# Transposed conditioning weights, a pipelined first projection and a new order of the fills in a hybrid decoder layer

**Profile.** One profiled execution on the slowest core, in us unless ns is written; L12 is line 12 of the kernel. 1 busy time (PEld: TensorE's weight loads), 2 busy tenths in 40 slices (PEclk: granted clock), 3 DMA queues, 4 the chain that ended last, 5 costly groups with the idle time before them and its releaser, 6 DMA issues.

```text
span 502.9 us, 10453 instructions; the slowest of 8 cores (499.2 to 502.9 us)
## 1 busy us (share of the span) xinstructions
PE 387.4 (77%) x3596; PEld 198.7 (40%) x3596; DVE 370.9 (74%) x513; ACT 354.6 (71%) x558; POOL 59.0 (12%) x76
## 2 busy tenths in 40 slices
PE   0024689959858995989979768778978888997994
PEld 0024334424323442334434323445555665543441
DVE  1586748486686878898889855689688897577776
ACT  3110578977978987586877797987778998755552
POOL 1022000000000010000000000024244544500000
PEclk9999999969979999799999999766789999998999
DMA  8999955050020256022180004400460000466796
GB/s 231 335 324 210 210 100 153 0 167 2 1 83 2 72 104 119 1 84 52 34 206 5 2 0 177 160 2 3 75 96 3 3 5 1 128 207 209 284 299 214
DMA packets 15779, 54.86 MB, mean 109 GB/s; under 512 B 1648, under 2 KB 3824, under 8 KB 14064
## 3 DMA queue, kind: packets, MB, share of 16 engines
q1 hardware_dynamic: 12960, 45.81, 29.1%
q0 software_dynamic: 2768, 8.39, 10.1%
HBM read 52.10 MB, written 10.49 MB: 124 GB/s over the span
## 4 chain that ended last, share of the span: by engine, by line
PE 32%; ACT 21%; DVE 19%; issue 13%; DMA 11%; SPq 1%; POOL 1%; DVEq 1%; ACTq 0%; POOLq 0%
DMA big<-x 11%; PE ps L700 9%; PE ps L536 6%; PE ps L517 4%; ACT big L900 4%; PE ps L657 3%; DVE big L1203 3%; PE ps L531 3%; DVE big L1109 3%; PE ps L628 2%; ACT L784 2%; DVE big L1139 2%; ACT big L720 2%; ACT big L784 1%; DVE big L1141 1%
## 5 line engine op out<-in xcount | busy, mean ns | idle before, releaser
L536 PE MATMUL ps<-big 128*128 128x512 bf16 x384 | 92.6, 392 | 8.8 <-DVE big L1141 8.8
L900 ACT ACTIVATE big<-ps 128x1024 bf16<-128x1024 f32 x76 | 75.0, 1028 | 10.1 <-PE ps L628 9.9
L1203 DVE TENSOR_TENSOR big<-big 128x1024 bf16<-128x1024 bf16 x76 | 63.2, 867 | 16.6 <-ACT big L900 16.4
L517 PE MATMUL ps<-big 128*128 128x512 bf16 x256 | 64.7, 408 | 8.1 <-ACT big L734 4.3
L657 PE MATMUL ps<-big 128*64 128x128 bf16 (+2 forms) x1136 | 59.1, 245 | 12.2 <-DVE big L1203 9.8
L700 PE MATMUL ps<-big 128*128 128x512 bf16 x256 | 57.6, 387 | 3.5 <-DVE big L1260 3.5
L536 PEld LDWEIGHTS ps<-big 128*128 128x128 bf16 x384 | 37.5, 100 | 55.2 <-issue 17.4
L628 PE MATMUL ps<-big 64*128 64x32 bf16 (+1 forms) x984 | 45.5, 225 | 7.8 <-ACT big L900 5.9
L517 PEld LDWEIGHTS ps<-big 128*128 128x128 bf16 x256 | 25.0, 103 | 52.6 <-issue 30.1
L628 PEld LDWEIGHTS ps<-big 64*128 64x128 bf16 x984 | 33.0, 137 | 30.7 <-issue 30.7
L493 PE MATMUL ps<-big 128*128 128x128 bf16 x128 | 11.9, 269 | 39.8 <-DVE big L1005 38.0
(11 more groups left out here) (120 smaller groups left out, 636.8 us busy)
## 6 DMA issues: line engine op xcount, KB each, us to landing
big<-x SPq DMA_DIRECT2D x32, 512.0 KB, 6.0
big<-w_ada SPq DMA_DIRECT2D x8, 1024.0 KB, 18.9
out<-big SPq DMA_DIRECT2D x15, 512.0 KB, 3.1
big<-w_att POOLq DMA_DIRECT2D x4, 1024.0 KB, 14.2
big<-w_ada SPq DMA_DIRECT2D x8, 512.0 KB, 4.7
big<-vscr SPq DMA_DIRECT2D x2, 2048.0 KB, 9.8
big<-w_lru POOLq DMA_DIRECT2D x8, 256.0 KB, 29.2
vscr<-big SPq DMA_DIRECT2D x1, 2048.0 KB, 13.4
```

Of the source, the lines that this page charges most:

```text
L517: ins = pe.matmul(o, lhsT=WX[g][:, cj, kc, :], rhs=hT[:, kc, tc * 512:(tc + 1) * 512], start=(kc == 0), stop=(kc == 7))
L536: ins = pe.matmul(o, lhsT=hT[:, kc, i * 128:(i + 1) * 128], rhs=W_[:, kc, :], start=(kc == 0), stop=(kc == 7))
L900: act.activation(out=Pt[pt], in_=view(ps[:, sb_ * 512:sb_ * 512 + 1], [[512, 2], [1, 512]]), func=AF.Exp, scale=0.125).then_inc(sem("a_e"), 1)
L1203: dve.tensor_tensor(out=pv, in0=pv, in1=mview, op=ALU.mult).then_inc(sem("v_p"), 1)
```

**Old kernel.**

| what | value |
|---|---|
| median of 3 runs | 512.9 us (506.42 to 522.14) |
| profiled execution | 504.4 us; span of its slowest core 502.9 us |
| spans of the 8 cores | 499.2 to 502.9 us |
| granted TensorE clock, mean of each core | 0.909 to 0.930 |
| busy TensorE, VectorE, ScalarE, GpSimd | 387.4, 370.9, 354.6, 59.0 us |
| chain that ended last | PE 32%, ACT 21%, DVE 19%, issue 13%, DMA 11% |

**Reference program.**

```python
for l in range(DEPTH):                     # DEPTH 1, x (8, 2048, 1024), one sequence per core
    mod = jnp.einsum('bd,de->be', jax.nn.silu(c), w_ada[l]) + b_ada[l]
    shift, scale, gate = jnp.split(mod, 3, axis=-1)
    h = rms_norm(x, norm_pre[l]) * (1.0 + scale[:, None, :]) + shift[:, None, :]
    proj = jnp.einsum('bsd,de->bse', h, w_in[l])          # 1024 -> 6 * 512
    xa, ga, q, k, v, gb = jnp.split(proj, SPLIT_IDX, axis=-1)
    xa = causal_depthwise_conv(xa, conv_w[l], conv_b[l])
    ya = rg_lru(xa, ...) * jax.nn.silu(ga)
    ya = rms_norm(ya, norm_rec[l])
    qh, kh = rotary(heads(q), positions) * HEAD_DIM ** -0.5, rotary(heads(k), positions)
    # three dilated windows, merged by the softmax of their log-sums
    att = ...
    yb = rms_norm(att.reshape(B, S, D_ATT) * jax.nn.silu(gb), norm_att[l])
    mix = jnp.einsum('bse,ed->bsd', jnp.concatenate([ya, yb], axis=-1), w_out[l])
    x = x + gate[:, None, :] * rms_norm(mix, norm_post[l])
```

**Change tried.** The host hands over the shift and scale parts of w_ada transposed, as 16 blocks of 128 output columns (scale and shift alternating), and c also as a row. TensorE spreads c over the partitions, ScalarE takes its silu, and VectorE multiplies each block with it and sums along the free axis, so that a column of modulation is done with each block. The angles and their sines come ahead of the sums. The first norm and all eight scaled copies of the first 512 tokens are on ScalarE, and the first slot's two projections follow copy by copy. The loads are ordered anew; the compact gate weights are half as wide. Slot 0 has no fills, and the rest are shifted to later slots; x's transposes come one slot pair later and behind two fills.

```diff
+FILL = [[], [("q", 0), ("q", 1), ("q", 2)], [("q", 3)], [("v", 0), ("v", 1), ("v", 2), ("v", 3)]]
+FILL += [[("q", 4), ("v", 4), ("q", 5), ("v", 5)], [("q", 6), ("v", 6), ("q", 7), ("v", 7), ("q", 8)]]
+FILL += [[("v", 8), ("q", 9), ("v", 9), ("q", 10)], [("v", 10), ("q", 11), ("v", 11), ("v", 12), ("v", 13)]]
+FILL += [[("q", 12), ("v", 14), ("q", 13), ("v", 15), ("q", 14)], [("q", 15), ("k", 0), ("k", 1)]]
+FILL += [[("k", 2 + 3 * s), ("g", 2 * s), ("k", 3 + 3 * s), ("g", 1 + 2 * s), ("k", 4 + 3 * s)] for s in range(4)]
+FILL += [[("k", 14), ("k", 15), ("g", 8), ("g", 9), ("g", 10)], [("g", 11), ("g", 12), ("g", 13), ("g", 14), ("g", 15)]]
...
-XN_SLOT = {0: 1, 2: 2, 4: 3}
-XT_SLOT = {1: 1, 3: 2, 5: 3}
+XN_SLOT = {2: 1, 4: 2, 6: 3}
+XT_SLOT = {3: 1, 5: 2, 7: 3}
...
-GATE_PART = {6: (0, 1), 7: (2,), 9: (3, 4), 10: (5, 6), 11: (7,)}
+GATE_PART = {7: (0,), 8: (1,), 9: (2, 3, 4), 10: (5, 6), 11: (7,)}
...
+            for t in range(4):
+                ld_x(t)
+            for n in range(16):
+                ld_ada(n)
...
+            sp.wait_ge(sem("ld_wq"), 16)
             for t in range(4, NB):
                 ld_x(t)
...
+            pool.wait_ge(sem("ld_wada9"), 16)
             load_x(0, 0)
             load_x(1, 0)
-            pool.wait_ge(sem("ld_wada6"), 16)
+            pool.wait_ge(sem("ld_wada15"), 16)
+            load_x(0, 1)
+            load_x(1, 1)
+            load_w("q")
+            load_x(0, 2)
+            load_x(1, 2)
+            pool.wait_ge(sem("ld_x2"), 32)
+            load_x(0, 3)
+            load_x(1, 3)
             load_w("v")
-            load_w("q")
...
+            def spread_c():
...
+                for h in range(2):
+                    ins = pe.matmul(bank(2 + h), lhsT=ones32[0:1, :], rhs=c_row[:, h * 512:(h + 1) * 512], start=True, stop=True)
...
+            def in_proj_first():
+                o = [turn(PROJI[0, g]) for g in range(2)]
+                for kcs in (range(7), (7,)):
+                    for g in range(2):
+                        pe.wait_ge(sem("ld_p%s0" % "xg"[g]), 16)
+                        for kc in kcs:
+                            pe.wait_ge(sem("a_hT"), kc + 1)
+                            ins = pe.matmul(o[g], lhsT=WX[g][:, 0, kc, :], rhs=hT[:, kc, 0:512], start=(kc == 0), stop=(kc == 7))
...
-                    for p in range(2, len(FILL[s])):
-                        fill(s, p)
+                    for p in range(2, max(4, len(FILL[s]))):
+                        if s in XT_SLOT and p < 4:
+                            x_transpose(XT_SLOT[s], 2 * p - 4)
+                            x_transpose(XT_SLOT[s], 2 * p - 3)
+                        if p < len(FILL[s]):
+                            fill(s, p)
...
+            act.activation(out=SCR, in_=ps[:, 1024:2048], func=AF.Silu).then_inc(sem("a_scr"), 1)
...
+            for b in range(4):
+                act.activation(out=xn[b], in_=xs[b], func=AF.Identity, scale=smc(SM_RSTD + b)).then_inc(sem("a_xn"), 1)
+            for kc in range(8):
+                p, kk = kc // 2, kc % 2
+                act.wait_ge(sem("t_xT"), p + 1)
+                act.wait_ge(sem("v_mod"), 2 * kc + 2)
+                act.activation(out=hT[:, kc, 0:512], in_=bank16(tr_bank(("x", 0, p)))[:, kk * 512:(kk + 1) * 512],
+                               func=AF.Identity, scale=smc(SM_G1 + kc), bias=smc(SM_SHIFT + kc)).then_inc(sem("a_hT"), 1)
...
+            def ada_sum(n):
+                dve.wait_ge(sem("ld_wada%d" % n), 16)
...
+                dve.scalar_tensor_tensor(out=wadaT[n], in0=wadaT[n], scalar=1.0, in1=SCR, op0=ALU.mult, op1=ALU.mult,
+                                         accum_out=smc(SM_RAW + n)).then_inc(sem("v_acc"), 1)
...
+            def ada_column(n):
+                kc = n // 2
+                dve.wait_ge(sem("v_acc"), n + 1)
+                if n % 2 == 0:
+                    dve.wait_ge(sem("v_b1"), 1)
+                    dve.tensor_scalar(out=smc(SM_G1 + kc), in0=smc(SM_RAW + n), scalar1=ppc(PP_NPRE + kc), scalar2=smc(SM_B1 + kc),
+                                      op0=ALU.mult, op1=ALU.add).then_inc(sem("v_mod"), 1)
                 else:
...
+                    dve.tensor_tensor(out=smc(SM_SHIFT + kc), in0=smc(SM_RAW + n), in1=ppc(PP_BSH + kc), op=ALU.add).then_inc(sem("v_mod"), 1)
```

More of the change, by code:

```diff
@@ L37 @@
 SM_SC, SM_G1, SM_SHIFT, SM_C4, SM_N4, SM_N8, SM_SS, SM_STD, SM_RSTD = 0, 8, 16, 24, 28, 32, 36, 52, 68
[L38 to L47, removed]
+SM_CARRY, SM_ONE, SM_SSP, SM_STDP, SM_RSTDP, SM_POSF, SM_SP, SM_HB, SM_LNH, SM_B1, SM_RAW = 84, 88, 96, 112, 128, 144, 160, 164, 172, 173, 181
+FILL = [[], [("q", 0), ("q", 1), ("q", 2)], [("q", 3)], [("v", 0), ("v", 1), ("v", 2), ("v", 3)]]
[4 more added lines that the diff above has]
+FILL += [[("k", 14), ("k", 15), ("g", 8), ("g", 9), ("g", 10)], [("g", 11), ("g", 12), ("g", 13), ("g", 14), ("g", 15)]]
 NS = 16
@@ L67, in build_program @@
     pos_d = nc.dram_tensor("pos", [128, NB], I32, kind="ExternalInput").ap()
-    wada_d = nc.dram_tensor("w_ada", [D, 3 * D], F32, kind="ExternalInput").ap()
+    wadaT_d = nc.dram_tensor("w_adaT", [2 * D, D], F32, kind="ExternalInput").ap()
+    wadag_d = nc.dram_tensor("w_adag", [D, D], F32, kind="ExternalInput").ap()
+    crow_d = nc.dram_tensor("c_row", [1, D], F32, kind="ExternalInput").ap()
     rows_d = nc.dram_tensor("rows", [1, 4 * D], F32, kind="ExternalInput").ap()
@@ L175, in tanh_a @@
             return RR[s % 2] if s < NS - 2 else (T1, T2)[s % 2]
-        o_wada = [o_QT, o_QT + 2048, o_V, o_V + 2048, o_LT, o_LT + 2048, o_LT + 4096, o_KT + 2048]
-        wada_sl = [f32v(o, 2048) for o in o_wada]
-        acc = f32v(o_R, 2048)
+        wadaT = [f32v(o + i * D, D) for o, n in ((o_LT, 6), (o_KT + 2048, 2), (o_QT, 4), (o_V, 4)) for i in range(n)]
+        SCR = f32v(o_R, D)
+        c_row = f32v(o_R + D, D, 0, 1)
         xs = [f32v(o_sgb + s * D, D) for s in range(4)]
@@ L257, in build_program @@
         for s_ in range(NS + 1):
+            TR += [("qk", i) for i in before(s_)]
             if s_ in XT_SLOT:
                 TR += [("x", XT_SLOT[s_], p) for p in range(4)]
-            TR += [("qk", i) for i in before(s_)]
             if s_ == GN_SLOT:
@@ L334, in _, with ld_ada @@
         def _(sp):
+            sp.dma_start(out=c_row, in_=crow_d).then_inc(sem("ld_crow"), 16)
+            sp.dma_start(out=posi, in_=pos_d).then_inc(sem("ld_pos"), 16)
             sp.dma_start(out=pp, in_=pp_d).then_inc(sem("ld_pp"), 16)
-            def ld_ada(kc):
-                sp.dma_start(out=wada_sl[kc], in_=wada_d[kc * 128:(kc + 1) * 128, 0:2 * D]).then_inc(sem("ld_wada%d" % kc), 16)
+            def ld_ada(n):
+                sp.dma_start(out=wadaT[n], in_=wadaT_d[n * 128:(n + 1) * 128, :]).then_inc(sem("ld_wada%d" % n), 16)
             def ld_x(blk):
-                if blk >= 4:
-                    sp.wait_ge(sem("v_xn"), blk - 3)
+                if 4 <= blk < 8:
+                    sp.wait_ge(sem("a_xn"), blk - 3)
+                elif blk >= 8:
+                    sp.wait_ge(sem("v_xn"), blk - 7)
                 sp.dma_start(out=xs[blk % 4], in_=x_d[blk * 128:(blk + 1) * 128, :]).then_inc(sem("ld_x%d" % (blk % 4)), 16)
-            ld_ada(0)
-            sp.dma_start(out=posi, in_=pos_d).then_inc(sem("ld_pos"), 16)
-            ld_x(0)
-            sp.dma_start(out=mask32, in_=mask_d).then_inc(sem("ld_mask"), 16)
[L349 to L354, removed]
+            for t in range(4):
+                ld_x(t)
+            for n in range(16):
+                ld_ada(n)
+            sp.dma_start(out=wbd.rearrange("p g m -> p (g m)"), in_=wbd_d).then_inc(sem("ld_wbd"), 16)
+            sp.dma_start(out=mask32, in_=mask_d).then_inc(sem("ld_mask"), 16)
+            sp.wait_ge(sem("ld_wq"), 16)
             for t in range(4, NB):
                 ld_x(t)
-            sp.wait_ge(sem("v_xn"), NB)
+            sp.wait_ge(sem("v_xn"), NB - 4)
             for kc in range(8):
@@ L361, in _ @@
                     sp.wait_ge(sem("v_accg"), kc - 1)
-                sp.dma_start(out=wg_sl[kc % 2], in_=wada_d[kc * 128:(kc + 1) * 128, 2 * D:3 * D]).then_inc(sem("ld_wg%d" % (kc % 2)), 16)
+                sp.dma_start(out=wg_sl[kc % 2], in_=wadag_d[kc * 128:(kc + 1) * 128, :]).then_inc(sem("ld_wg%d" % (kc % 2)), 16)
             for i in range(2):
@@ L420, in _ @@
             pool.memset(ones64, 1.0).then_inc(c, 1)
-            pool.wait_ge(sem("ld_wada4"), 16)
+            pool.wait_ge(sem("v_acc"), 3)
+            for cj in range(4):
+                pool.memset(XA[cj][:, 0:4], 0.0).then_inc(sem("p_xa0"), 1)
+            pool.wait_ge(sem("ld_wada9"), 16)
             load_x(0, 0)
             load_x(1, 0)
-            pool.wait_ge(sem("ld_wada6"), 16)
-            load_w("v")
-            load_w("q")
[L428 to L434, removed]
+            pool.wait_ge(sem("ld_wada15"), 16)
[7 more added lines that the diff above has]
+            load_x(1, 3)
+            load_w("v")
             def tail(s):
```

(106 more changed lines are left out.)

38 lines of the change are left out of this document (19 added, 19 removed).

**After the run.** The kernel now needs 1.8% more time.

The change takes 514.43 us (median of 4 runs, 513.15 to 518.17), the kernel before 509.66 beside it: a ratio of 1.0176, interval 1.0134 to 1.0218. The ratio goes by fast runs alone, and two of the four executions of the kernel before (512.90 and 522.14 us) were longer than the others (506.08 and 506.42 us), so it is not the quotient of the two medians. The change makes the kernel 1.8% slower, some 9 us. The profiled execution of the change is the longest of the four (518.17 us), so in what follows positions are medians over the eight cores unless one core is named.

The account below looks back on a forecast made before the run. At the start the modulated activations were taken as the bound, themselves bound by transfers. Savings of 11, some 5 and some 3 us made nearly 20; with some coming back, 19 net: 512.9 to 494 us, range 484 to 506.

Parts of the forecast that it names:

- the sum: Whole-kernel count: slot 0 through nearly 20 us earlier, some coming back, 19 us net, from 512.9 to 494 us.
- Slot 0 is through nearly 20 us earlier: At the start: 11 us from the gap, some 5 from hidden projections, some 3 from the loads' order.
- The 3 us for the new order of the loads: At the start: the 10 MB needed first come without lru and attention weights between them, worth some 3 us.
- a small subtraction: After the start: some gain comes back, as the same bytes must arrive at 195 GB/s between 56 and 69 us.
- Slots 1 to 3 get few fills and wait; their fills move to the last slots: Early slots wait; their fills go to late slots, where TensorE is busy 46.18 of 54 us.
- 8 us of room: In the last slots: TensorE, busy 46.18 of 54 us, has 8 us left for the moved fills.
- Four slots of ScalarE and VectorE work run ahead.: In exchange for the moved fills this work runs ahead, while slots at 203 to 239 us stay at TensorE's limit.
- Attention and output are untouched.: After the slots: the change leaves attention and output as they were; no time was counted for them.
- The way to the other side, 514 us.: Late slots TensorE-bound at a lower clock, early slots stall for weights until the lead is gone: 514 us; chance slower 0.04.

**Why the prediction was wrong.**

The prediction was 19 us faster, 494 us. Measured were 514.43 us, slower by 1.8%. The base of 512.9 us from which the 19 us were taken was itself some 6 us long: beside the later runs the kernel before took 506.57 and 504.89 us.

**The main cause.** The change takes work out of the first slots, in which the kernel waits for transfers, and puts it into later slots, which have no room. The piece that decides is the norm and the transposes of x's groups, moved two slots back, with the parts of the conditioning gate, whose weights are loaded behind the last norm. With these put back (the transposes ahead of the fills again, and the loading of x's second group no longer behind the q weights) and all else of the change kept, the kernel ran 0.35% faster than the kernel before (504.47 beside 506.57 us) in place of 1.8% slower. Slots 6, 7 and 9, which get the moved work, take 20.2, 21.9 and 24.7 us in the change and 16.3, 14.4 and 21.1 with the old places: together 15.0 us less, for 7.2 us more in slots 0 and 1. With the transposes alone put back ahead of the fills, in the new slots, the kernel was still 1.3% slower (511.02 us).

**What the sum left out.** This is the step that failed by most, and the sum had it at nothing without a reason: it holds no term for x's norm and transposes, though the diff shows them in slots 2 to 7. The rows of the kernel before had the price: its slots with a norm take 20.6 and 19.2 us and those with transposes 17.5 and 16.8, where its slots 6 and 7, without either, take 14.6 and 12.4. In the change slots 6 and 7 are a norm slot and a transpose slot.

**"Slot 0 is through nearly 20 us earlier", counted as a gain.** The mechanism of the start was right: from the start of the last weighted sum to the first projected tile's copy pass 3.2 us, and the first copy comes at 45.6 us in place of 58.1, 12.5 us earlier. The 3 us for the new order of the loads did not come: the last sum starts at 42.5 us in the median core, 2.0 us later than before. Slot 1 starts 20.5 us earlier (54.3 in place of 74.8 us), as forecast, but 7.9 of that is slot 0 itself, which lost its fills and its norm; that the number fits is in part luck. Nor is the lead a gain by itself. With the new start and the slots of before the kernel was 0.35% slower (508.36 us): TensorE stood for 12.14 us until the q and v weights landed, with the transfer queues full, and its fills began at 59.43 us, where they had begun at 59.93 (core 5). The prediction had the row for it (a transfer share of 0.97 over the first 56 us) and used it for a small subtraction only. It had the v weights land at about 65 us; in the change they are asked for only at 64.8 (core 5).

**"Slots 1 to 3 get few fills and wait; their fills move to the last slots", with 8 us of room.** By the start of slot 5 the change has done 12 fills, and the kernel before 20. The room was read as TensorE's idle time in a window. But a slot is a chain through TensorE, ScalarE and VectorE, and a fill there also brings copies, and for q and k the rotary and a transpose. The last two slots grew by 9.9 us. What the fill table is worth depends on what stands around it: with the old start and the old order of the loads, the new table and the later k and g weights made the kernel 2.1% slower; with the new start and the norm in its old place, the new table and the new order of the weight loads together made it 0.7% faster (504.47 beside 508.36 us): slot 0, in which the early fills wait for their weights, fell from 31.3 to 13.7 us. Slot 2 with its single fill took 19.7 us, as with four: there the fill had been free. With three fills brought forward into that slot, and norm and transposes in their old places, the kernel took 500.36 us, 0.9% faster than before, still far from the forecast 19 us.

**"Four slots of ScalarE and VectorE work run ahead."** They did, as far as slot 5, which starts 22.4 us earlier; by the first exponential of the attention the change is 7.0 us late.

**"Attention and output are untouched."** The attention took 121.6 us in place of 119.4, where the other kernels took 119.4 to 120.4; these 2 us were not isolated.

**The way to the other side, 514 us.** It named the fuller late slots, the later requests for weights and a lower clock; its clock of 0.89 in two stretches stands in one of its rows only, and the other late row has 0.97. The time came out as named, and the late slots did lose; slot 9 lost too, but slots 8 to 10 together only 0.6 us. The early slots did not use up the lead, and no lower clock is needed for the loss: the old start with the new slots had nearly the same slot lengths at a mean granted clock of 0.93 and was slower still, 523.41 us.

**What to carry to other kernels.**

A shorter chain at the start pays only as far as the transfers behind it let the next work begin: before a start is rebuilt, look at what the first step after it waits for, and when that lands. Work that runs while the kernel waits for loads can be nearly free, as three fills in slot 2 were here, and loses that when it is moved, so each moved piece should be priced by the length of the slots that already have it, and not by the idle time of one engine. Where slots repeat, a table of their lengths, one row for each kernel, shows within one profiled run whether a start or an order is at fault.

**What the runs showed of the hardware.**

The length of a slot with given work was very stable: with the old and the new start, slots 2 to 15 of the new order agreed within 1.2 us, and eight of the fourteen within 0.1. A wait cost more than its length where TensorE stood in it: with the new start and the old slots TensorE stood 12.14 us, its granted clock over the first 8 matmuls of the fills was 0.50, and the 32 matmuls of the first fills took 9.38 us in place of 7.07 at 1.00 (core 5). Against the steady slot lengths the granted TensorE clock differed between cores of one execution. In the window from 236 to 293 us of the change's profiled execution core 6, the slowest, shows 0.81 with TensorE busy for 56.14 of 57 us (its row stands in the section on the result); core 5 in the same window:

```profile
236.00:293.00 57.00, 52.00 (x269) 23.29 (x268) 51.07 (x77) 41.37 (x61) 0.74 (x4) 0.97 0.16 47
```

Core 5, at 0.97, is busy for less of it. Core 6 ended at 516.5 us and core 5 at 508.3, so the lower clock goes with the spread between the cores of one execution. That the slots lose without it, the old start with the new slots shows (0.93).
